# A two-layer decoder trunk: the first half's input and norm by quarters of tokens, the first group's rotated tiles first, value weights asked for later

## Chip, cores and metric

The kernel runs on 8 cores of one Trainium2 chip, each core on its own sequence of a batch of eight; the cores exchange nothing. The metric is the time of one execution in device microseconds of the slowest core. Three runs of the kernel before gave 2168.53 us as their median (2162.6 to 2170.31).

## What is computed

Two layers, each of three sub-layers with a norm ahead of and behind them. The change lies in the first sub-layer of the first layer:

```python
h = rms_norm(x, g_mix_pre[l])                     # x: 2048 tokens x 1024 channels
a_val, a_gate, b_x, b_gate, q, k, v = jnp.split(h @ w_in[l], IN_SPLITS, axis=-1)
y_a = conformer_conv_mixer(a_val, a_gate, ...)    # gated, conv of 31 taps, layer norm, silu
y_b = griffin_recurrent_mixer(b_x, b_gate, ...)   # conv of 4 taps, linear recurrence, gelu gate
y_c = dilated_attention_mixer(q, k, v, cos, sin)  # q and k rotated by position, three windows
y = jnp.concatenate([y_a, y_b, y_c], axis=-1) @ w_out[l]
x = x + rms_norm(y, g_mix_post[l])
```

with `rms_norm(x, g) = x * rsqrt(mean(x*x) + EPS) * g`. Attention to 256 memory tokens and a gated feed-forward with a conv of 3 taps follow.

## The kernel before

Everything is kept with channels on the 128 partitions and tokens along the row. Tokens come in two halves of 1024 (h = 0, 1) and four quarters of 512 (tb, or tq inside a half). x is held in XA and XB (`XH[0]`, `XH[1]`), 8 pieces of 128 channels each, f32; the normed halves in HA and HB (`HH`), bf16.

A norm goes through four engines. ScalarE squares a piece (`act_pre`, line 260) into a ring of four slots SQX, TensorE multiplies it with a matrix of 1/1024 (MEAN) and so sums over the channels into a PSUM bank (`pe_stat_x`, line 227), ScalarE takes the root as a logarithm and an exponential into RS (`act_root`, lines 239 and 243), and VectorE multiplies x, the gain and RS into HA (`dve_pre`, line 294). In the first norm of all, VectorE shares the squares (`dve_first`, line 274: the second quarter).

The input projection (`pe_project`) goes over groups g = 0, 1 and in them over quarters tq = 0, 1. A weight tile is 1024 x 128, so an output tile of 128 channels and 512 tokens is 8 matmuls (`pe_proj`, line 342). Ahead of a group stand its tiles b_x and b_gate for both quarters (32 matmuls), then the four rotation tiles of the first quarter (32), two value blocks of 128 tokens (`pe_v`, line 450, 16), the four rotation tiles of the second quarter, and two value blocks. After both groups come a_gate and a_val (64). Between value blocks a side task is stepped by `weave.tick()`: the sums of the second half's norm, 4 matmuls at each step.

VectorE turns the four rotation tiles of a quarter into rotated q and k (`dve_rope`, lines 603 and 609: four products with cos and sin, then a difference and a sum into a slot of STG), and SP copies each of them in 8 pieces to QT or KT (line 665). STG lies in the space of XA (first half) or XB (second half), so the first rotation waits until XA has been read (`stored`). The convolution's input UPB and the recurrence's input BX lie there too; VectorE's memset of UPB's edge (line 542) waits for all eight moves of the half.

Every engine has its queue in program order, written out by hand, with semaphores between them; there is no scheduler. Weight tiles go through a ring of four slots WS in the order of `Weights.order`. POOL asks for tile n once tile n - 4 has been used for the last time (`pool_feed`, line 371), which is its use for the second quarter of a half (`used=tq == 1`). POOL also asks for the value weights WV (line 617), in rows of 256 bytes, and the gate weights GW. SP asks for PAR, XA (line 1751), cos and sin (CSN, line 647) and, after a wait for a weight tile, for XB (line 652). All eight pieces of XB count on one semaphore, xin4.

Of the kernel before, what the change touches and what calls it, by code (L numbers as in the profile page):

```python
# [14 lines left out]
TB = 512  # L15
# [20 lines left out]
SEMAPHORES = ["setup_sp", "setup_pool", "masks", "xin0", "xin1", "xin2", "xin3", "xin4", "sqv", "xst0", "xst1", "xre0", "xre1", "consts", "full", "sq", "rs", "h", "x",  # L36
# [128 lines left out]
def program(nc, bk, wts, dr, sb, psum):  # L165
# [6 lines left out]
    UPB, STG, X4, TAPS, EYE, SGT, AC, BG, BX = (sb[n] for n in ("UPB", "STG", "X4", "TAPS", "EYE", "SGT", "AC", "BG", "BX"))  # L172
# [77 lines left out]
    def act_pre(act, nm):  # L250

        l, kind, h = nm
        for c in range(8):
            for tq in range(2):
                slot, prev = bk.take("sqx", 4, (nm, c, tq))
                if nm == FIRST and tq:
                    continue
# [8 lines left out]
    FIRST = (0, "mix_pre", 0)  # L266

    def dve_first(dve):

        for c in range(8):  # L270
            for w in bk.due("dve", x_made(FIRST, c), *([("sq_used", FIRST, c - 2, 1)] if c >= 2 else [])):
                dve.wait_ge(*w)
            x = XH[0][:, c, tbs(1)]
            dve.tensor_tensor(out=SQX[:, bk.slot("sqx", (FIRST, c, 1)), :], in0=x, in1=x, op=ALU.mult).then_inc(
                *bk.hit("sqv", ("sq", FIRST, c, 1)))

    def x_made(nm, c):

        l, kind, h = nm
        if kind == "mix_pre":  # L280
            return ("x_in", h, c // 2) if l == 0 else ("x", (l - 1, "ffn_post", h), c)
# [95 lines left out]
    def h_events(l, kind, tb):  # L377
        return lambda kc: [("h", l, kind, kc, tb // 2)]
# [31 lines left out]
    def pe_project(pe, weave, l, h):  # L410
        if l == 0 and h == 0:
            run(pe_stat_x(pe, (l, "mix_pre", 0)))
# [40 lines left out]
    def act_project(act, weave, l, h):  # L453
        if l == 0 and h == 0:
            run(act_pre(act, (l, "mix_pre", 0)))
# [63 lines left out]
    def dve_project(dve, weave, l, h):  # L519
        if l == 0 and h == 0:  # L520
            dve_first(dve)
            run(dve_pre(dve, (l, "mix_pre", 0)))
# [72 lines left out]

# [1370 lines left out]
```

## Time and profile before

| | |
|---|---|
| median of three runs | 2168.53 us (2162.6 to 2170.31) |
| the profiled execution | 2167.96 us |
| its span on the slowest core (core 6) | 2166.4 us |
| spans of the eight cores | 2149.2 to 2166.4 us, granted clock 0.969 to 0.977 |
| busy: TensorE, VectorE, ScalarE, GpSimd | 93%, 59%, 54%, 23% |
| chain that ended last | TensorE 73%, VectorE 9%, ScalarE 8%, issue 6%, DMA 2% |

The page comes from one execution on the slowest core. Busy time is summed per engine; the chain follows the work that ended last back through what released it, so an engine's share of the chain is time in which it, and nothing else, set the pace. PE is TensorE, PEld its weight loads, DVE VectorE, ACT ScalarE, POOL GpSimd, SP the queue that asks for most transfers. A "q" behind an engine's name is its instruction queue.

### The profile page before, as it was taken

To read this page: it belongs to the slowest core of one execution; us is meant where nothing else is said; L and a number is where in the kernel's file an instruction comes from. 1 tells how busy PE (TensorE), PEld (TensorE's weight loads), DVE (VectorE), ACT (ScalarE), POOL (GpSimd) and SP (SyncE) were. 2 spreads that over 40 slices of the span, in tenths; PEclk is the share of its full clock that TensorE was granted. 3 is DMA by queue.
4 is the path that set the end of the run, shared out by engine and by line. 5 is a ranking of instruction groups with operands and counts; after the bars stand their busy time and mean duration, and the time that the engine had idled before them with its cause. 6 is when DMAs were issued, how large, how long until landed. Compare 5 with 4: busy or idle time off the path is not lost.

```text
span 2166.4 us, 34363 instructions; the slowest of 8 cores (2149.2 to 2166.4 us)
## 1 busy us (share of the span) xinstructions
PE 2009.6 (93%) x12320; PEld 950.6 (44%) x12320; DVE 1271.4 (59%) x1297; ACT 1168.2 (54%) x1577; POOL 499.9 (23%) x530
## 2 busy tenths in 40 slices
PE   3989999999989999999989988999999999999995
PEld 1434555454434444444434445545543444444342
DVE  2567675463569732887066757746353986089703
ACT  2334887765555624665133468866665563265521
POOL 1112121200034521444011211111001443044410
PEclk9999999999999999999999989999999999999997
DMA  9567226651035643575467652456101465345643
GB/s 226 101 131 156 71 66 188 90 88 20 1 54 73 94 75 51 108 128 92 67 122 164 122 132 72 167 97 112 27 1 25 70 96 73 60 83 107 103 63 102
DMA packets 147108, 199.15 MB, mean 92 GB/s; under 512 B 59392, under 2 KB 82176, under 8 KB 146944
## 3 DMA queue, kind: packets, MB, share of 16 engines
q0 software_dynamic: 67168, 114.34, 35.8%
q1 hardware_dynamic: 62880, 78.42, 11.6%
q10 hardware_dynamic: 16896, 4.20, 0.9%
q8 instruction: 104, 1.70, 0.3%
q14 instruction: 60, 0.49, 0.1%
HBM read 272.99 MB, written 20.97 MB: 136 GB/s over the span
## 4 chain that ended last, share of the span: by engine, by line
PE 73%; DVE 9%; ACT 8%; issue 6%; DMA 2%; POOL 1%; SPq 1%; DVEq 0%; ACTq 0%; POOLq 0%
PE psum L353 24%; PE psum L1476 14%; PE psum L342 8%; PE psum L1317 5%; PE psum L1292 5%; PE psum L738 3%; PE psum L450 2%; PE psum L777 2%; PE psum L215 2%; PE psum L227 2%; PE psum L780 1%; PE psum L813 1%; DVE XA L315 1%; DVE HA L294 1%; PE psum L758 1%
## 5 line engine op out<-in xcount | busy, mean ns | idle before, releaser
L353 PE MATMUL psum<-HB,WS 128*128 128x512 bf16 x1408 | 310.6, 381 | 12.6 <-DVE GT L1533 9.9
L353 PE MATMUL psum<-HA,WS 128*128 128x512 bf16 x1408 | 310.7, 382 | 7.9 <-ACT RS L239 6.0
L1476 PE MATMUL psum<-G,WD 128*128 128x512 bf16 x1408 | 308.5, 379 | 0.0
L392 ACT ACTIVATE SQY<-psum 128x1024 bf16<-128x1024 f32 x96 | 98.3, 1024 | 354.4 <-PE psum L1476 250.4
L1574 POOL TENSOR_TENSOR G<-GT,UU 128x1024 bf16<-128x1024 f32 x88 | 217.4, 2470 | 203.8 <-ACT GT L1508 126.5
L1529 DVE SCALAR_TENSOR_TENSOR GT<-psum,PAR,GT 128x1023 f32<-128x1023 f32 x88 | 112.5, 1279 | 240.8 <-ACT GT L1498 240.4
L353 PEld LDWEIGHTS psum<-HB,WS 128*128 128x128 bf16 x1408 | 137.2, 98 | 183.0 <-issue 22.6
L353 PEld LDWEIGHTS psum<-HA,WS 128*128 128x128 bf16 x1408 | 137.5, 98 | 177.0 <-issue 15.8
L1476 PEld LDWEIGHTS psum<-G,WD 128*128 128x128 bf16 x1408 | 137.8, 98 | 166.1
L371 POOL DMA_DIRECT2D WS<-w_up x176 | 98.4, 559 | 465.0 <-PE psum L353 360.6
L861 ACT ACTIVATE PP<-psum 128x1024 bf16<-128x1024 f32 (+2 forms) x128 | 121.0, 952 | 27.4 <-PE psum L738 27.3
L1529 DVE SCALAR_TENSOR_TENSOR UU<-psum,PAR,UU 128x1023 f32<-128x1023 f32 x88 | 112.5, 1279 | 38.1 <-ACT UU L1498 37.6
L342 PE MATMUL psum<-HA,WS 128*128 128x512 bf16 x512 | 121.1, 396 | 13.7 <-DVE HA L294 8.2
L1317 PE MATMUL psum<-PM,BM 128*128 128x512 bf16 x512 | 120.1, 390 | 8.1 <-ACT DN L1398 6.9
L342 PE MATMUL psum<-HB,WS 128*128 128x512 bf16 x512 | 117.0, 389 | 10.2 <-DVE UPB L550 10.2
L1078 DVE TENSOR_TENSOR PP<-PP,MSK 128x1024 bf16<-128x1024 bf16 (+2 forms) x128 | 91.9, 724 | 52.0 <-ACT PP L861 50.8
L1533 DVE SCALAR_TENSOR_TENSOR GT<-psum,PAR,GT 128x1022 f32<-128x1022 f32 x88 | 112.8, 1282 | 9.5 <-DVE GT L1529 0.5
L1533 DVE SCALAR_TENSOR_TENSOR UU<-psum,PAR,UU 128x1022 f32<-128x1022 f32 x88 | 112.8, 1282 | 9.2
L305 DVE SCALAR_TENSOR_TENSOR HB<-HB,PAR,RS 128x1024 f32<-128x1024 f32 x24 | 30.2, 1278 | 147.9 <-ACT RS L243 147.9
L603 DVE TENSOR_TENSOR RT<-psum,CSN 128x512 f32<-128x512 f32 x128 | 80.5, 684 | 61.2 <-PE psum L342 61.1
L738 PE MATMUL psum<-QT,KT 64*128 64x128 bf16 (+1 forms) x1072 | 101.1, 309 | 16.5 <-ACT PP L861 8.0
L1498 ACT ACTIVATE UU<-psum,PAR 128x1024 f32<-128x1024 f32 (+1 forms) x88 | 106.3, 1208 | 0.0
(180 smaller groups left out, 3178.7 us busy)
## 6 DMA issues: line engine op xcount, KB each, us to landing
WS<-w_up POOLq DMA_DIRECT2D x176, 256.0 KB, 4.0
WD<-w_dn POOLq DMA_DIRECT2D x64, 352.0 KB, 4.6
WS<-w_in POOLq DMA_DIRECT2D x64, 256.0 KB, 5.1
VR<-vd SPq DMA_DIRECT2D x24, 512.0 KB, 4.5
XA<-xT SPq DMA_DIRECT2D x16, 512.0 KB, 11.0
XB<-xT SPq DMA_DIRECT2D x16, 512.0 KB, 14.6
WS<-w_out POOLq DMA_DIRECT2D x32, 256.0 KB, 4.5
WK<-w_mkv POOLq DMA_DIRECT2D x16, 512.0 KB, 10.4
```

Of the source, the lines that this page charges most:

```text
L342: mm = pe.matmul(ps[b], WS[:, s, kc, :], rhs(kc), start=kc == 0, stop=kc == 7)
L353: mm = pe.matmul(ps[b + tq], WS[:, s, kc, :], rhs(kc, tq), start=kc == 0, stop=kc == 7)
L371: pool.dma_start(out=WS[:, n % 4, :, :], in_=w_source(w)).then_inc(*bk.hit("ws%d" % (n % 4), ("w", w), by=16))
L738: mm = pe.matmul(ps[b + hh][:, c - nq:c], KT[rows(hh), p, keys], QT[rows(hh), p, queries], start=True, stop=True)
L861: act.activation(out=dst[:, :, 0:wd], in_=pair(bk.bank(tile)).rearrange("p (a t) -> p a t", a=2)[:, :, 0:wd], func=AF.Exp, scale=0.125).th ...
L1292: mm = pe.matmul(ps[b + tq], AM[:, dc, at:at + 128], HH[h][:, dc, tbs(tq)], start=dc == 0, stop=dc == 7)
L1317: mm = pe.matmul(ps[b + tq], BM[:, kc, 128 * oc:128 * oc + 128], PM[:, kc, tbs(tq)], start=kc == 0, stop=kc == 7)
L1476: mm = pe.matmul(ps[b + tq], WD[:, n % 3, i, :], G[:, gc, tbs(tq)], start=gc == 0, stop=gc == NGC - 1)
L1498: act.activation(out=out[:, 2 * h:HT], in_=psum[:, b * TB + 2 * h:b * TB + HT], func=AF.Identity, bias=par(l, "ffn_conv_b", cc), scale=par ...
L1529: dve.scalar_tensor_tensor(out=out[:, 1:HT], in0=psum[:, b * TB:b * TB + HT - 1], scalar=par(l, "ffn_conv_w", 3 * cc + 1), in1=out[:, 1:HT ...
L1533: dve.scalar_tensor_tensor(out=out[:, 2:HT], in0=psum[:, b * TB:b * TB + HT - 2], scalar=par(l, "ffn_conv_w", 3 * cc), in1=out[:, 2:HT], o ...
L1574: pool.tensor_tensor(out=G[:, gc, :], in0=conv_buf(gc, 0), in1=conv_buf(gc, 1), op=ALU.mult).then_inc(*bk.hit("g", ("g", l, h, gc)))
```

## The change

The first half of the first layer is treated apart. Its input comes in two quarters (`sp_first`), each with its own semaphores and its own norm: a bank, two SQX slots (even pieces squared by ScalarE, odd ones by VectorE) and half a slot width of RS. The four rotation tiles of group 0 are projected for the first quarter, then the second quarter's norm and rotation tiles, then b_x and b_gate, then four value blocks. The weight order of this one half starts with tiles 8 to 11. STG of this half moves to STGF, in the space of T2a. POOL waits for the second quarter's input before it asks for WV, and SP's wait ahead of XB is for weight tile 6 and no longer for tile 8.

```diff
-                self.order += [("in", l, h, i) for i in (4, 6, 8, 9, 10, 11, 5, 7, 12, 13, 14, 15, 2, 0, 3, 1)]
+                start = (8, 9, 10, 11, 4, 6) if l == 0 and h == 0 else (4, 6, 8, 9, 10, 11)
+                self.order += [("in", l, h, i) for i in start + (5, 7, 12, 13, 14, 15, 2, 0, 3, 1)]
...
+    FIRSTQ = [(0, "mix_pre", 0, tq) for tq in range(2)]
+
+    def pe_first_stat(pe, tq):
+        nm = FIRSTQ[tq]
+        tile = ("norm", nm)
+        b, emptied = bk.open_tile(tile, hold=True)
+        for c in range(8):
+            for w in bk.due("pe", ("consts",), ("sq", nm, c), *(emptied if c == 0 else [])):
+                pe.wait_ge(*w)
+            pe.matmul(ps[b], MEAN, SQX[:, 2 * tq + c % 2, :], start=c == 0, stop=c == 7).then_inc(
+                *bk.hit("full", ("sq_used", nm, c), *([("full", tile)] if c == 7 else [])))
+        bk.close_tile(tile)
+
+    def act_first(act, tq):
+
+        nm = FIRSTQ[tq]
+        for c in range(0, 8, 2):
+            for w in bk.due("act", ("x_in", 0, tq, c // 2), *([("sq_used", nm, c - 2)] if c else [])):
+                act.wait_ge(*w)
+            act.activation(out=SQX[:, 2 * tq, :], in_=XH[0][:, c, tbs(tq)], func=AF.Square).then_inc(*bk.hit("sq", ("sq", nm, c)))
+        act_root(act, nm, TB)
+
+    def dve_first(dve, tq):
+
+        nm = FIRSTQ[tq]
+        for c in range(1, 8, 2):
+            for w in bk.due("dve", ("x_in", 0, tq, c // 2), *([("sq_used", nm, c - 2)] if c > 1 else [])):
...
+            x = XH[0][:, c, tbs(tq)]
+            dve.tensor_tensor(out=SQX[:, 2 * tq + 1, :], in0=x, in1=x, op=ALU.mult).then_inc(*bk.hit("sqv", ("sq", nm, c)))
+
+    def dve_first_pre(dve, tq):
...
+            dve.scalar_tensor_tensor(out=HH[0][:, c, tbs(tq)], in0=XH[0][:, c, tbs(tq)], scalar=par(0, "g_mix_pre", c),
+                                     in1=RS[:, bk.slot("rs", nm), 0:TB], op0=ALU.mult, op1=ALU.mult).then_inc(
...
         for i, (g, tq) in enumerate(GROUPS):
-            if tq == 0:
+            first = l == 0 and h == 0 and g == 0
+            if tq == 0 and not first:
                 pe_tiles(pe, l, h, (("b_x", g, 4 + g), ("b_gate", g, 6 + g)))
+            if first and tq:
+                pe_first_stat(pe, 1)
...
+            if first:
+                if tq:
+                    pe_tiles(pe, l, h, (("b_x", g, 4 + g), ("b_gate", g, 6 + g)))
+                    for blk in range(4):
+                        pe_v(pe, l, blk)
+                        weave.tick()
+                continue
...
+                if l == 0 and h == 0 and i == 0 and qk:
+                    dve_first(dve, 1)
+                if l == 0 and h == 0 and i == 1 and qk == 0:
+                    dve_first_pre(dve, 1)
...
+    def staged(l, h):
+        return STG[h] if l or h else STGF
...
-        pool_feed(pool, wts.index[("in", l, 0, 4)] + 3)
+        pool_feed(pool, wts.index[("in", l, 0, 4 if l else 8)] + 3)
+        if l == 0:
+            for w in bk.due("pool", *[("x_in", 0, 1, i) for i in range(4)]):
+                pool.wait_ge(*w)
         pool.dma_start(out=WV.rearrange("p k (a c) -> p k a c", a=4), in_=dr["w_in"][l, 16:20].rearrange("a p k c -> p k a c")).then_inc(
...
+    def sp_first(sp, tq):
+        for c in range(8):
+            sp.dma_start(out=XH[0][:, c, tbs(tq)], in_=dr["xT"][c * 128:(c + 1) * 128, tbs(tq)]).then_inc(
+                *bk.hit("xin%d" % (5 * tq + c // 2), ("x_in", 0, tq, c // 2), by=16))
+
     def sp_project(sp, l, h):
         for tq in range(2):
+            if l == 0 and h == 0 and tq:
+                sp_first(sp, 1)
...
-            for w in bk.due("sp", ("w", ("in", 0, 0, 8))):
+            for w in bk.due("sp", ("w", ("in", 0, 0, 6))):
                 sp.wait_ge(*w)
...
-            for w in bk.due("act", ("full", tile), ("lam", l), *([("lru_out", l, 0)] if it else [])):
+            for w in bk.due("act", ("full", tile), ("lam", l), *([("lru_out", l, 0)] if it else moved(l, 0))):
...
-            for c in range(8):
-                sp.dma_start(out=XH[0][:, c, :], in_=dr["xT"][c * 128:(c + 1) * 128, hts(0)]).then_inc(
-                    *bk.hit("xin%d" % (c // 2), ("x_in", 0, c // 2), by=16))
+            sp_first(sp, 0)
...
+    put("STGF", [128, 4, 2, TB], BF16, t["T2a_at"])
```

TensorE's queue from its start, before: the sums of the norm, b_x and b_gate together with the first quarter's rotation tiles (64 matmuls), two value blocks, the second quarter's rotation tiles, and the second half's sums (4 at a time) between value blocks.

```order
L227 MATMUL psum<-SQX,MEAN 128x512 x16
L342 MATMUL psum<-HA,WS 128x512 x64
L450 MATMUL psum<-WV,HA 128x512 x16
L342 MATMUL psum<-HA,WS 128x512 x32
L450 MATMUL psum<-WV,HA 128x512 x8
L227 MATMUL psum<-SQX,MEAN 128x512 x4
L450 MATMUL psum<-WV,HA 128x512 x8
L227 MATMUL psum<-SQX,MEAN 128x512 x4
```

And now (L274 is a sum of the first half's norm, L228 one of the second half's, L371 a projection, L491 a value block):

```order
L274 MATMUL psum<-SQX,MEAN 128x512 x8
L371 MATMUL psum<-HA,WS 128x512 x32
L274 MATMUL psum<-SQX,MEAN 128x512 x8
L371 MATMUL psum<-HA,WS 128x512 x64
L491 MATMUL psum<-WV,HA 128x512 x24
L228 MATMUL psum<-SQX,MEAN 128x512 x4
L491 MATMUL psum<-WV,HA 128x512 x8
L228 MATMUL psum<-SQX,MEAN 128x512 x4
```

The rotation tiles of the first quarter stand first, the second quarter's sums behind them; the 64 are its rotation tiles and b_x, b_gate. The same 120 projection and value matmuls stand ahead of the second half's first sums in both.

SP's queue from its start, before, with what each waits for (s_ws2 is the semaphore of weight slot 2, s_rot that of a rotation):

```order
L1749 DMA PAR<-par 128x320 x2
L1751 DMA XA<-xT 128x1024 x8
L647 DMA CSN<-cos 128x512
L647 DMA CSN<-sin 128x512
L647 DMA CSN<-cos 128x512
L647 DMA CSN<-sin 128x512
L652 DMA XB<-xT 128x1024 [waits s_ws2]
L652 DMA XB<-xT 128x1024 x7
L665 DMA QT<-STG_61 32x512 [waits s_rot]
```

And now:

```order
L1808 DMA PAR<-par 128x320 x2
L691 DMA XA<-xT 128x512 x8
L706 DMA CSN<-cos 128x512
L706 DMA CSN<-sin 128x512
L691 DMA XA<-xT 128x512 x8
L706 DMA CSN<-cos 128x512
L706 DMA CSN<-sin 128x512
L711 DMA XB<-xT 128x1024 [waits s_ws1]
L711 DMA XB<-xT 128x1024 x7
L724 DMA QT<-STGF 32x512 [waits s_rot]
```

XA comes as 16 transfers of half the row length, with the first quarter's cos and sin between; XB and the moves behind it stand at the same place but behind the second filling of weight slot 1 instead of the first filling of slot 2.

VectorE's queue now, from the first squares:

```order
L294 TENSOR_TENSOR SQX<-XA 128x512 x4
L302 SCALAR_TENSOR_TENSOR HA<-XA,PAR,RS 128x512 x8
L652 TENSOR_TENSOR RT<-psum,CSN 128x512 x4
L658 TENSOR_TENSOR STGF<-RT 128x512 x2
L294 TENSOR_TENSOR SQX<-XA 128x512 x4
L652 TENSOR_TENSOR RT<-psum,CSN 128x512 x4
L658 TENSOR_TENSOR STGF<-RT 128x512 x2
L302 SCALAR_TENSOR_TENSOR HA<-XA,PAR,RS 128x512 x8
```

Before, eight squares, eight scalings of 1024 tokens and then the rotations stood there; now the second quarter's squares stand behind the first rotation and its scaling behind the second.

## Rows read from the trace of the kernel before

**Rows 1.** The page: busy time, share and instructions of each engine.
```profile
PE 2009.6 (93%) x12320; PEld 950.6 (44%) x12320; DVE 1271.4 (59%) x1297; ACT 1168.2 (54%) x1577; POOL 499.9 (23%) x530
```

**Rows 2.** The chain of waits, 0 to 170 us: start, length, what.
```profile
7.86 22.66 DMA XA<-xT
...
34.60 1.06 ACT RS L243
...
35.76 9.67 DVE HA L294 x8
...
119.96 6.73 DMA KT<-STG
```

**Rows 3.** The timeline, 0 to 90 us: start, length, engine, line, operation [idle before].
```profile
30.68 1.29 DVE L274 TENSOR_TENSOR SQX<-XA 128x512 bf16<-128x512 f32 x2 [2.79 <-DMA XA<-xT]
...
37.19 0.59 PE L342 MATMUL psum<-HA,WS 128*128 128x512 bf16 x1 [3.89 <-DVE HA L294]
...
48.50 0.15 PEld L342 LDWEIGHTS psum<-HA,WS 128*128 128x128 bf16 x1 [0.28 <-issue]
...
51.05 9.16 PEld L342 LDWEIGHTS psum<-HA,WS 128*128 128x128 bf16 x43 [0.27 <-issue]
...
57.36 1.89 DVE L603 TENSOR_TENSOR RT<-psum,CSN 128x512 f32<-128x512 f32 x3 [0.97 <-PE psum L342]
59.16 1.28 DVE L609 TENSOR_TENSOR STG<-RT 128x512 bf16<-128x512 f32 x2
...
62.52 0.58 ACT L470 CAST VS<-psum 128x512 bf16<-128x512 f32 x1 [7.99 <-PE psum L450]
...
65.26 1.66 ACT L260 ACTIVATE SQX<-XB 128x512 bf16<-128x512 f32 x3
...
72.63 1.03 PE L227 MATMUL psum<-SQX,MEAN 128*128 128x512 bf16 x4
...
75.22 1.22 PE L227 MATMUL psum<-SQX,MEAN 128*128 128x512 bf16 x4
```

**Rows 4.** Weight tiles asked for in 0 to 60 us; XA's last two pieces.
```profile
L371 POOL DMA_DIRECT2D WS<-w_in x6: 528/535/670, 1.6 to 54.3; - x6
DMA to landing us min/median/max: 3.7/11.0/17.5
...
L1751 SPq DMA_DIRECT2D XA<-xT x2: 648/693/738, 7.1 to 7.9; - x2
DMA to landing us min/median/max: 19.4/21.0/22.7
```

**Rows 5.** Transfer rate, 0 to 60 us in 40 slices.
```profile
GB/s 0 163 77 145 176 160 209 242 303 306 307 186 144 205 216 321 325 317 205 177 278 338 349 330 330 319 277 295 294 268 232 178 170 87 85 138 23 101 74 0
```

**Rows 6.** XB in the first 60 us: durations of issue, first and last start, landing.
```profile
L652 SPq DMA_DIRECT2D XB<-xT x8: 328/1387/4736, 17.0 to 29.7; - x8
...
DMA to landing us min/median/max: 16.3/18.5/21.1
```

**Rows 7.** WV: issues of the first 60 us; its landing in the second layer.
```profile
WV<-w_in POOLq DMA_DIRECT2D x1, 1024.0 KB, 49.4
...
DMA to landing us min/median/max: 11.1/11.1/11.1
```

**Rows 8.** Reloads of x later in the kernel: issue by time, last pieces, landing.
```profile
320.41 19.00 SPq L1186 DMA_DIRECT2D XA<-xT  x7
...
L1186 SPq DMA_DIRECT2D XA<-xT x1: 652/652/652, 324.0 to 324.0; - x1
DMA to landing us min/median/max: 11.2/11.2/11.2
...
L1186 SPq DMA_DIRECT2D XA<-xT x1: 328/328/328, 339.1 to 339.1; - x1
...
L1186 SPq DMA_DIRECT2D XB<-xT x2: 451/548/644, 346.8 to 347.5; - x2
DMA to landing us min/median/max: 11.2/12.1/13.0
```

More of the change, by code:

```diff
@@ L34 @@
 W_IN_EXT = 2560
-SEMAPHORES = ["setup_sp", "setup_pool", "masks", "xin0", "xin1", "xin2", "xin3", "xin4", "sqv", "xst0", "xst1", "xre0", "xre1", "consts", "full", "sq", "rs", "h", "x",
+SEMAPHORES = ["setup_sp", "setup_pool", "masks", "xin0", "xin1", "xin2", "xin3", "xin4", "xin5", "xin6", "xin7", "xin8", "sqv", "xst0", "xst1", "xre0", "xre1", "consts", "full", "sq", "rs", "h", "x",
               "y", "ynorm", "ws0", "ws1", "ws2", "ws3", "wv", "gw", "csn0", "csn1", "rope", "rot", "mv0", "mv1", "mv2", "mv3", "xf0", "xf1", "xf2", "vs", "vd0", "vd1",
@@ L171, in program @@
         sb[n] for n in ("WV", "VS", "GW", "CSN", "RT", "QT", "KT", "VR", "PP", "P2", "OS", "R2", "CA"))
-    UPB, STG, X4, TAPS, EYE, SGT, AC, BG, BX = (sb[n] for n in ("UPB", "STG", "X4", "TAPS", "EYE", "SGT", "AC", "BG", "BX"))
+    UPB, STGF, STG, X4, TAPS, EYE, SGT, AC, BG, BX = (sb[n] for n in ("UPB", "STGF", "STG", "X4", "TAPS", "EYE", "SGT", "AC", "BG", "BX"))
     UBS, US, T1S, T2S, T3S = (sb[n] for n in ("UBS", "US", "T1S", "T2S", "T3S"))
@@ L255, in act_pre @@
                 slot, prev = bk.take("sqx", 4, (nm, c, tq))
-                if nm == FIRST and tq:
-                    continue
                 for w in bk.due("act", x_made(nm, c), *[("sq_used", *key) for key in prev]):
@@ L280, in x_made @@
         if kind == "mix_pre":
-            return ("x_in", h, c // 2) if l == 0 else ("x", (l - 1, "ffn_post", h), c)
+            return ("x_in", 1, c // 2) if l == 0 else ("x", (l - 1, "ffn_post", h), c)
         return ("x", (l, {"mem_pre": "mix_post", "ffn_pre": "mem_post"}[kind], h), c)
@@ L377, in h_events @@
     def h_events(l, kind, tb):
+        if l == 0 and kind == "mix_pre" and tb < 2:
+            return lambda kc: [("hq", kc, tb)]
         return lambda kc: [("h", l, kind, kc, tb // 2)]
@@ L411, in pe_project @@
         if l == 0 and h == 0:
-            run(pe_stat_x(pe, (l, "mix_pre", 0)))
+            pe_first_stat(pe, 0)
         if h == 0:
@@ L454, in act_project @@
         if l == 0 and h == 0:
-            run(act_pre(act, (l, "mix_pre", 0)))
+            for tq in range(2):
+                act_first(act, tq)
         if h == 0:
@@ L520, in dve_project @@
         if l == 0 and h == 0:
-            dve_first(dve)
-            run(dve_pre(dve, (l, "mix_pre", 0)))
+            dve_first(dve, 0)
+            dve_first_pre(dve, 0)
         elif h == 0:
@@ L605, in dve_rope @@
         for ab in range(2):
-            before = [("moved", l, h, n - 4)] if n >= 4 else [("h", l, "mix_pre", 7, 1), *stored(l, h)] if h else stored(l, h)
+            before = [("moved", l, h, n - 4)] if n >= 4 else [("h", l, "mix_pre", 7, 1), *stored(l, h)] if h else stored(l, h) if l else []
             for w in bk.due("dve", ("rope", l, h, n, 2 * ab + 1), *before):
                 dve.wait_ge(*w)
-            dve.tensor_tensor(out=STG[h][:, slot, ab, :], in0=RT[:, 2 * ab, :], in1=RT[:, 2 * ab + 1, :],
+            dve.tensor_tensor(out=staged(l, h)[:, slot, ab, :], in0=RT[:, 2 * ab, :], in1=RT[:, 2 * ab + 1, :],
                               op=(ALU.subtract, ALU.add)[ab]).then_inc(*bk.hit("rot", ("rot", l, h, n, ab)))
@@ L665, in sp_project @@
                         sp.dma_start(out=(QT, KT)[qk][at:at + 32, 2 * g + hd // 2, tbs(2 * h + tq)],
-                                     in_=STG[h][32 * hd:32 * hd + 32, slot, ab, :]).then_inc(*bk.hit("mv%d" % slot, ("moved", l, h, n), by=16))
+                                     in_=staged(l, h)[32 * hd:32 * hd + 32, slot, ab, :]).then_inc(*bk.hit("mv%d" % slot, ("moved", l, h, n), by=16))
                 blk = 8 * h + 2 * i + qk
@@ L1774, in put @@
         t[name] = nc.alloc_sbuf_tensor_at(name, shape, dtype, offset=offset)[:]
+        t[name + "_at"] = offset
         return offset + n
```

10 lines of the change are left out of this document (4 added, 6 removed).

## The prediction

> **What bounds the kernel now.** I read the page first, then the chain of waits of the first 170 us, then the timeline of that stretch, then the transfers. Over the whole span TensorE is busy 93% [rows 1], so a gain has to come from the few places where it is not. The change touches the first of them. The chain from the start [rows 2] shows 22.66 us in which nothing is waited for but the last pieces of XA (7.86 to 30.5), then root, scaling and projection one behind the other: the exponential that ends the root (34.60), VectorE's scaling of 1024 tokens (35.76, 9.67 us for 8 pieces), and only from 45.4 a TensorE without gaps. It has finished 7 of the first 96 projection matmuls by then. The chain leaves TensorE again at about 106 for VectorE's rotations and SP's moves, whose last landing (6.73 us from 119.96) frees the space that the next values are written to.
>
> The reader sees three facts in the timeline [rows 3]. The last piece of XA has landed at 30.65 and the first projection starts at 37.19. At 48.50 the weight loads still come every 0.43 us (0.15 of work and 0.28 idle), 512 columns at the level of 1.2 GHz; from 51.05, 43 loads take 9.16 us, 0.216 us each, the level of 2.4 GHz. And the second half's norm has its first four sum matmuls at 72.63 and its second four from 75.22, ending 76.44. The page's own clock row reads full speed through all of it, so I go by the spacing.
>
> Transfers [rows 4 to 6]: the fourth weight tile was asked for at 3.3 and landed 17.5 us later, at 20.8; the last XA piece was asked for at 7.9 and landed 22.7 later, 30.6. XB is asked for from 17.0 and has landed at 50.8 (29.7 + 21.1), 22 us before TensorE needs it. WV takes 49.4 us beside all that and 11.1 us alone in the second layer.
>
> **The change part by part.** The profiled execution took 2167.96 us (span 2166.4), 0.6 under the median of the three runs, so the sum is made against 2168.0.
>
> *Input by quarters.* What must have landed before the first norm falls to PAR 0.33 MB, the four weight tiles 1.05 MB and half of XA 2.10 MB: 3.48 MB. The rate row [rows 5], added up in its slices of 1.5 us, reaches that at 18.3; the old tiles with the same bytes (weights and four pieces of XA) had landed at 20.8 [rows 4]. I take X0 = 20. It could be 18, since WV's short rows are no longer between, or much later if a row costs the same whatever its length (a rival below). CSN and the second quarter are 2.6 MB more, some 10 us at the 250 to 300 GB/s of the row, so X1 = 30, and nothing waits for it before X0 + 19.
>
> The Trainium skill (DMA: Bandwidth & Descriptors, on arbitration) has each engine drain a whole packet of one queue before it turns to the other. By that the order of the pieces would shift, the bytes before X0 would not; the sum stays the same.
>
> *Norm of 512 tokens.* Before, 6.5 us from landing to first projection. Halves of square pair, sums, logarithm, exponential (1.06) and first scaling (1.2) save about 2.5. First projection at M = X0 + 4.0 = 24. VectorE now makes a piece in 0.6, so 8 take 4.9. Then 24 matmuls: all fast 5.2, or 13 slow and 11 fast 8.0. I take 7.1, so the quarter's rotation tiles end at M + 12.
>
> *The second quarter's norm on TensorE.* It stands behind those tiles, and each engine has one SQX slot per quarter, so a square waits for the sum matmul before last. A round trip is about 0.62 + 0.25 + 0.2 = 1.1 us, three of them and the first pair: sums end at M + 16.1, VectorE's last square at M + 15.7. VectorE then first does the second rotation: four products (1.89 for three, so 0.63 each) and two sums 1.28, 3.8 in all [rows 3]. Scaling starts at M + 19.5, projection at M + 20.2, 8 paced matmuls end at M + 25. TensorE has idled 4 us and I charge the second tile at the slow level, 3.45: T1 = M + 28.5 = 52.5. Left alone TensorE would then run on: 72 matmuls (16 rotation, 32 b_x and b_gate, 24 values) at 0.216 are 15.6, and 1.1 for five still slow: the second half's sums at 69.2 instead of 72.6. That is a gain of **3.4 us**, all the change can give if nothing else is late.
>
> *What is late next: XB.* SP's wait before XB moves from the weight tile ("in",0,0,8), in flight at the start, to ("in",0,0,6), which POOL can only ask for when tile 9 has been used for the second quarter, at T1. A weight tile lands 3.7 us after being asked for in a quiet stretch (the least of six) [rows 4]; I take 4.1, so SP issues XB from 56.6, 40 us later than before. All eight pieces count on one semaphore, and ScalarE waits for all. How long eight take when the rings are otherwise free is seen later in the kernel [rows 8]: 7 pieces from 320.41, the last at 324.0 + 11.2 = 335.2, which is 14.8 us; and the reload of XB with two of XA, 10 pieces from 339.1 to 347.5 + 13.0 = 360.5, 21.4 us. Both are 2.1 us a piece, 17 for eight. So R = 56.6 + 17 = **73.6**, against 69.2.
>
> Behind R: ScalarE squares four slots (0.55 each, [rows 3]: 1.66 for three), casts a value tile (0.58) and squares four more, 5.0, and the second four sums end at R + 5.5 = 79.1 instead of 76.4. That is **+2.7 us**. From there on TensorE's row is the old one (64 projections, values, sums), and so are the root, the weave of the second half's scaling into the rotations, the moves and the wait before UPB's memset. That wait stays although STGF lies elsewhere, so I expect the shift to pass whole.
>
> *Hidden edits.* WV is asked for at X1 = 30 and lands by 42 [rows 7]; values are needed at about 62. Weight tiles 4 and 6 land at 53 and 57, for uses at about 57 and 60; without that cover one would cost 1 to 3. SP's moves of the first rotation stand behind XB and its wait, from about 64 instead of 60.5; four groups of eight take 20 us, to 84, and the fifth rotation comes at about 92. The moved wait on ScalarE's first gate stands 10 us behind landings that VectorE has already waited for. No table load is added.
>
> **Sum:** first quarter and norm −3.4 at the sums, XB's lateness +6.1: 2168.0 + 2.7 = **2170.7 us**, no change that can be measured. Its own range is 2163 to 2178: X0 ±2, clock ±2, the load 14 to 22 us.
>
> **Rivals.**
> (a) XB is in time. It needs a load under 12.6 us from the wait's end (69.2 − 56.6), or that much earlier a T1. For it: the rate row has stretches over 300 GB/s [rows 5]. Against it: both reloads at 2.1 us a piece [rows 8]. All of 3.4 comes, and up to 4 more if X0 is 18 and the clock stays up: 2164.6 down to 2160.
> The Trainium skill (HBM Reference, Specifications) puts an effective share of about 358 GB/s to each core. By it XB's 4.19 MB would be an estimated 11.7 us and the sum this rival; the reloads show 250 GB/s with issue and landing in.
> (b) The slower side: the load goes as the first one of the kernel did, eight XA pieces from 2.0 to 30.6 [rows 4], 28.6 us. The place is the second half's sums on TensorE. It speaks for it that weight tiles 5, 7, 12 and 13 are asked for in the same stretch and share the engines row by row; against it, that WV is gone by then. Price: R = 85.2, +14.3, 2182. From a load of 25 us on it is slower by over 0.5%.
> (c) Rows of 2 KB cost as much as rows of 4 KB. Then the 16 half pieces take as long as 16 whole ones, X0 stays near 30, and the shift is +2.7 + 10 = 2181. For it: in the first 20 us weight tiles of 2 KB rows and XA of 4 KB rows land together, row for row [rows 4]. Against it: the rate row rises and falls with what is moved.
> (d) The change does less than it says because the second norm ends later than its input: VectorE's first rotation may wait longer for a slow TensorE, 2 to 3 us. That is inside the forecast's range, 2173.
>
> **Chances.** Forecast with (d) 0.67; (a) 0.20; (b) 0.06; (c) 0.04; something I have not seen 0.03. About 0.5% (10.8 us) is what a measurement of this kernel tells from no change. (a) stays inside it, so faster has 0.04, mostly the unseen; slower 0.09 from (b), (c) and the upper edge; same 0.87. The range for 8 in 10: 2160 to 2180, low end (a) at its best, high end just short of (b) and (c).
>
> **What would show it.** The first squares' last pair at 20 rather than 30; first projection near 24; a hole of some 8 us in TensorE between 36 and 44 with eight sums in it; XB's issue at 55 to 58; its landing near 73; ScalarE's idle before the first square of XB ended by a transfer, and TensorE's idle before the second half's first sums some 4 us. If that idle is absent, (a) holds; if over 12 us, (b). The last move should land near 129 instead of 126.7. I would be wrong in kind if TensorE waited for WV, for a weight tile or for CSN in the first 80 us, or if the shift at 80 us were gone at 130.

## The result, and the profile after

| | before | after |
|---|---|---|
| median, seven runs each | 2168.53 us | 2183.22 us |
| ratio of the times | | 1.0068 [1.0049, 1.0086], +14.7 us |
| the profiled execution | 2167.96 us | 2178.18 us |
| its slowest core: span | 2166.4 us (core 6) | 2176.6 us (core 3) |
| mean span of its eight cores | 2157.0 us | 2172.6 us |
| UPB's memset, mean of the eight cores | 123.0 us | 137.3 us |

The kernel became slower by 0.7%, and its median lies outside the predicted range. Two of the seven executions of each kernel fell into a slower state, in which the cores of one die or of both run at a lower granted clock: every ratio in this document leaves such executions out, so a median can lie far above its ratio, and the median of the other five is 2164.4 us before and 2178.2 after. It is the size of the change that missed: +14.7 us, where +2.7 was forecast. The profiled executions alone understate it (+10.2), because the core of before that stood in them is the latest of its eight at UPB's memset (126.8 against a mean of 123.0). The means are the better measure: +14.3 us at the memset and +15.6 at the end. Nearly all of the loss is made in the first 140 us, and it is kept.

The page's first part, now:

```profile
PE 2008.8 (92%) x12320; PEld 948.0 (44%) x12320; DVE 1272.0 (58%) x1305; ACT 1170.0 (54%) x1579; POOL 498.9 (23%) x530
```

TensorE does the same work in the same busy time as in [rows 1]; its span has grown around it. The chain of waits from the start (start, length, what), against [rows 2]:

```profile
7.58 14.79 DMA XA<-xT
22.51 0.64 ACT SQX L284
...
56.05 3.69 DMA WS<-w_in
...
64.27 20.91 DMA XB<-xT
85.27 0.64 ACT SQX L259
86.25 1.93 PE psum L228 x4
...
133.08 4.89 DMA KT<-STGF
```

Three rows tell it. XA's part of the chain is shorter (14.79 from 7.58, where it was 22.66 from 7.86). In its place stands 3.69 us of a weight tile that SP waits for, and behind it 20.91 us of XB's last piece, which was nowhere on the chain before. The last move, at 119.96 + 6.73 = 126.7 before, has landed at 133.08 + 4.89 = 138.0.

The timeline of the same core, 15 to 95 us, against [rows 3]:

```profile
22.51 0.63 ACT L284 ACTIVATE SQX<-XA 128x512 bf16<-128x512 f32 x1 [1.58 <-DMA XA<-xT]
...
26.80 11.71 PE L371 MATMUL psum<-HA,WS 128*128 128x512 bf16 x32 [2.51 <-DVE HA L302]
...
42.97 0.38 PE L274 MATMUL psum<-SQX,MEAN 128*128 128x512 bf16 x1 [0.51 <-DVE SQX L294]
...
47.23 18.64 PE L371 MATMUL psum<-HA,WS 128*128 128x512 bf16 x64 [3.88 <-DVE HA L302]
...
56.05 0.53 POOL L400 DMA_DIRECT2D WS<-w_in  x1 [2.53 <-PE psum L371]
...
59.81 5.15 SPq L711 DMA_DIRECT2D XB<-xT  x8
...
65.70 5.34 PE L491 MATMUL psum<-WV,HA 128*128 128x512 bf16 x24
...
68.35 0.39 ACTq L523 DMA_DIRECT2D vd<-VS  x1
...
85.27 0.63 ACT L259 ACTIVATE SQX<-XB 128x512 bf16<-128x512 f32 x1 [15.27 <-DMA XB<-xT]
...
85.80 1.65 ACT L259 ACTIVATE SQX<-XB 128x512 bf16<-128x512 f32 x3
...
86.25 1.93 PE L228 MATMUL psum<-SQX,MEAN 128*128 128x512 bf16 x4 [15.21 <-ACT SQX L259]
...
87.98 2.47 PE L491 MATMUL psum<-WV,HA 128*128 128x512 bf16 x8
...
90.29 1.03 PE L228 MATMUL psum<-SQX,MEAN 128*128 128x512 bf16 x4
```

The first half goes as the prediction drew it. The first projection starts at 26.8 where it started at 37.2, and the hole with the eight sums lies between 38 and 47. Then TensorE runs out of work at 71.0 and waits 15.2 us for squares of XB. All cores show it: 14.2 to 16.3 us. The second half's second sums end at 91.3; they ended at 76.4.

XB's row in the same trace, then the queues of the stretch from XB's issue to its landing, 59 to 85 us (packets, MB, share of the 16 engines' time):

```profile
L711 SPq DMA_DIRECT2D XB<-xT x8: 328/595/873, 59.8 to 64.3; - x8
...
DMA to landing us min/median/max: 7.7/16.3/20.9
```

```profile
q1 hardware_dynamic: 1940, 4.74, 62.8%
q0 software_dynamic: 605, 1.08, 30.3%
q10 hardware_dynamic: 528, 0.13, 2.3%
```

q1 is SP's queue (XB and moves), q0 is POOL's (weight tiles), q10 ScalarE's (value blocks that are stored, vd). The engines are busy 95% of these 26 us, and a third of that goes to the other two queues. TensorE's clock in six windows of 4 us (PE, PEld, DVE, ACT, POOL busy with counts, granted clock, transfer share, GB/s), of which four:

```profile
68.00:72.00 4.00, 3.05 (x15) 1.16 (x12) 0.00 (x0) 0.86 (x2) 0.00 (x0) 1.00 0.93 157
72.00:76.00 4.00, 0.00 (x0) 0.00 (x0) 0.00 (x0) 0.00 (x0) 0.00 (x0) 0.94 1.03 264
76.00:80.00 4.00, 0.00 (x0) 0.00 (x0) 0.00 (x0) 0.00 (x0) 0.00 (x0) 0.50 1.04 356
...
88.00:92.00 4.00, 4.00 (x17) 1.68 (x16) 0.00 (x0) 3.06 (x7) 0.00 (x0) 0.86 0.33 66
```

While TensorE idles the granted clock falls to 0.50, the 1.2 GHz level, and what follows is slower. The first four sums take 1.93 us where the next four take 1.03, but that is mostly ScalarE's pace: its squares come 0.55 us apart (1.65 for three), and each sum needs its square. The value block behind them shows the price. Its eight matmuls take 2.47 us, where the same block took 1.89 before:

```profile
73.49 1.89 PE L450 MATMUL psum<-WV,HA 128*128 128x512 bf16 x8
```

So the clock adds about 0.6 us to the wait.

### The profile page after: what moved, and what is told of

It reads as the page before. It is cut to its first block, busy times and chain, and to the rows that moved or that the text cites. A ratio compares the mean times of both kernels' runs of the same rounds, so it can differ in the third digit from the quotient of the medians.

```text
span 2176.6 us, 34420 instructions; the slowest of 8 cores (2166.0 to 2176.6 us)
## 1 busy us (share of the span) xinstructions
PE 2008.8 (92%) x12320; PEld 948.0 (44%) x12320; DVE 1272.0 (58%) x1305; ACT 1170.0 (54%) x1579; POOL 498.9 (23%) x530
## 4 chain that ended last, share of the span: by engine, by line
PE 68%; DVE 8%; ACT 8%; issue 6%; DMA 4%; SPq 4%; POOL 1%; DVEq 0%; ACTq 0%; POOLq 0%
PE psum L382 23%; PE psum L1535 14%; PE psum L371 6%; PE psum L1376 5%; PE psum L1351 5%; PE psum L797 3%; SPq L724 2%; PE psum L836 2%; DMA WS<-w_up 2%; PE psum L216 2%; PE psum L228 1%; PE psum L872 1%; PE psum L839 1%; SPq L1258 1%; PE psum L491 1%
## 5 line engine op out<-in xcount | busy, mean ns | idle before, releaser
L382 PE MATMUL psum<-HB,WS 128*128 128x512 bf16 x1408 | 311.7, 382 | 14.9 <-DMA WS<-w_up 6.6
L371 PE MATMUL psum<-HA,WS 128*128 128x512 bf16 x512 | 122.2, 396 | 12.9 <-DVE HA L302 6.4
L371 PE MATMUL psum<-HB,WS 128*128 128x512 bf16 x512 | 117.5, 389 | 6.9 <-DVE UPB L596 6.7
```

The lines of the kernel that those rows point to most:

```text
L371: mm = pe.matmul(ps[b], WS[:, s, kc, :], rhs(kc), start=kc == 0, stop=kc == 7)
L382: mm = pe.matmul(ps[b + tq], WS[:, s, kc, :], rhs(kc, tq), start=kc == 0, stop=kc == 7)
```

## The experiments

Theory A: the wait that SP now makes before XB is the whole loss, and XB's load is slow because of what moves beside it. Theory B: the new order of the first half (norm, tiles, stores) costs in itself. Theory C: WV, asked for at another time, is what matters. Tile 4 is the weight tile that b_x needs, the first to be loaded behind the four rotation tiles; the kernel after asks for it behind WV. Each ratio is against the kernel before on the same chip. The wait (its range over the cores), the memset and the span come from the eight cores of one profiled execution; the last two are means. The three kernels without a ratio were run once or twice only.

| kernel | ratio [95%] | TensorE's wait for squares of XB | UPB's memset | mean span |
|---|---|---|---|---|
| before | 1 | none | 123.0 | 2157.0 |
| after | 1.0068 [1.0049, 1.0086] | 14.2 to 16.3 | 137.3 | 2172.6 |
| XB early | 1.0003 [0.9994, 1.0013] | none | 122.6 | 2154.4 |
| before, XB late | 1.0052 [1.0037, 1.0067] | 7.7 to 12.9 | 132.5 | 2162.9 |
| WV early | 1.0093 [1.0075, 1.011] | 14.0 to 16.3 | 139.8 | 2175.7 |
| moves behind XB | no ratio | 13.7 to 15.0 | 136.8 | 2169.4 |
| weights behind XB | no ratio | 7.2 to 10.2 | 131.2 | 2159.7 |
| both behind XB | no ratio | 6.7 to 9.8 | 130.7 | 2161.4 |
| XB in time, sums earlier | 1.0025 [1.0013, 1.0036] | none | 124.9 | 2156.7 |
| the same, WV early | 1.0026 [1.0008, 1.0045] | none | 121.9 | 2154.0 |
| XB in two parts | 1.0038 [1.0025, 1.0051] | 4.3 to 6.7 | 128.2 | 2162.4 |
| sums earlier, two parts | 1.0035 [1.0012, 1.0058] | up to 5.3 | 122.3 | 2155.3 |
| the same, WV early | 1.0011 [0.9993, 1.0029] | 5.1 to 6.8 | 124.7 | 2155.3 |
| second part behind the stores, WV early | 0.9979 [0.9961, 0.9997] | none | 116.4 | 2152.0 |
| second part behind the stores | 0.997 [0.9952, 0.9989] | none | 117.1 | 2146.8 |

### Is it the wait before XB?

The kernel after, with XB asked for as soon as the second quarter has landed:

```diff
-            for w in bk.due("sp", ("w", ("in", 0, 0, 6))):
+            for w in bk.due("sp", *[("x_in", 0, 1, i) for i in range(4)]):
```

> The changed kernel with one wait altered: SP asks for XB as soon as the second quarter of XA has landed (31.8 us in the trace of the changed kernel) and no longer after weight tile 6 (59.8). Theory A, XB's lateness is the whole loss: TensorE's 15.2 us of idle before the second half's first sums go, the second four sums end near 75 instead of 91.3 (76.4 before the change), and the time is that of the kernel before or up to 4 us under it, about 2165 to 2168. Theory B, the split norm and its order cost time of their own: it stays 5 us or more above the kernel before. Theory C, XB and WV take each other's share of the DMA engines as before the change: WV, asked for in the same moment, lands later than the 65.7 at which the first value block starts, and a new wait of TensorE for WV takes the place of the old one, several us.

Measured 2162.77 us, ratio 1.0003. The wait for XB is gone on all cores, and with it the loss. But 1.0003 is no gain either. The timeline of core 4, the slowest:

```profile
31.49 5.24 SPq L711 DMA_DIRECT2D XB<-xT  x8
...
63.88 8.44 PE L371 MATMUL psum<-HA,WS 128*128 128x512 bf16 x31 [6.53 <-DMA WS<-w_in]
```

TensorE waits for weight tile 4, which POOL asked for at 51.75 and which took 11.88 us. Five cores wait 0.9 to 6.5 us there, three do not. Those three reach the memset at 118.1, 118.2 and 123.2, and core 3 (0.9 us of wait) at 117.9, against the mean of 123.0 before; so the gain that the prediction promised from the earlier start is there, mostly, where the tile is in time. Why is it late? WV is ahead of it in POOL's queue, and its row on that core is:

```profile
L669 POOL DMA_DIRECT2D WV<-w_in x1: 2492/2492/2492, 32.0 to 32.0; - x1
...
DMA to landing us min/median/max: 28.4/28.4/28.4
```

WV landed at 60.4; tile 4 followed at 63.6. On the next slowest core WV landed at 56.2 and the tile at 61.1.

The other direction, the kernel before with XB behind a tile that is asked for late:

```diff
-            for w in bk.due("sp", ("w", ("in", 0, 0, 8))):
+            for w in bk.due("sp", ("w", ("in", 0, 0, 11))):
```

> The kernel before with one wait altered: SP asks for XB only when weight tile 11, the sixth of the order, has landed (near 58 us instead of 17). Input, norm and order are those of before. Theory A: XB lands 25 us later, near 83, TensorE needs it at 72.6, and the time rises by 10 to 15 us, to about 2180, by this wait alone. Theory B: the lateness explains only part, the time rises by less than 7. The opening of the kernel should change too: without XB behind them WV and the gate weights land well before the 53 us of before.

Measured 2172.87, ratio 1.0052. Core 3's timeline:

```profile
57.40 5.93 SPq L652 DMA_DIRECT2D XB<-xT  x8
83.31 0.63 ACT L260 ACTIVATE SQX<-XB 128x512 bf16<-128x512 f32 x1 [19.83 <-DMA XB<-xT]
...
84.30 1.93 PE L227 MATMUL psum<-SQX,MEAN 128*128 128x512 bf16 x4 [12.86 <-ACT SQX L260]
```

With the old order and the old norm, XB late alone costs 11.3 us. Together the two say that A's first half holds and B is out as the cause of the loss.

### WV

The kernel after without POOL's wait ahead of WV:

```diff
-        if l == 0:
-            for w in bk.due("pool", *[("x_in", 0, 1, i) for i in range(4)]):
-                pool.wait_ge(*w)
```

> The changed kernel without POOL's wait ahead of WV: WV is asked for at once, behind the four weight tiles. It tells what the later asking is worth for the first quarter. If WV's short rows take a share of the engines, the first quarter lands 2 to 4 us later than 22.5 and all that follows moves with it, XB's load included, so the time is 2 to 4 us above the changed kernel's. If they don't matter, nothing moves and the time is the changed kernel's, about 2183.

Measured 2181.57, ratio 1.0093. The first quarter's last squares hardly know of it:

```profile
22.70 0.63 ACT L284 ACTIVATE SQX<-XA 128x512 bf16<-128x512 f32 x1 [2.98 <-DMA XA<-xT]
```

22.70 against 22.51, though WV now shares the engines with XA and takes 38.4 us instead of 13.4. These are two single cores. As a mean of the eight, the first projection starts at 26.9 where after has it at 26.1. So WV's later time bought the first quarter 0.8 us, less than the 2 to 4 expected. XB is asked for 1.1 us later (60.1 against 59.0), and the memset comes 2.5 us later. The intervals of this kernel and of after overlap, so that its time differs isn't shown.

### What fills the load of XB

XB took 25.2 us from its first issue to the first square of it, as a mean of eight cores; the prediction had 17. Three kernels hold back what moved beside it: the moves of the first rotation, the weight tiles from 5 on (four of them), and both. The added waits, on SP and on POOL:

```diff
-                for w in bk.due("sp", ("rot", l, h, n, 0), ("rot", l, h, n, 1)):
+                for w in bk.due("sp", ("rot", l, h, n, 0), ("rot", l, h, n, 1), *([("x_in", 1, 0)] if l == 0 and h == 0 and n == 0 else [])):
...
-            for x in bk.due("pool", *([("w_used", wts.order[n - 4])] if n >= 4 else [])):
+            for x in bk.due("pool", *([("w_used", wts.order[n - 4])] if n >= 4 else []), *([("x_in", 1, 0)] if n == 6 else [])):
```

> The changed kernel, and SP issues the first rotation's moves only when all of XB has landed, so that none of their 32 transfers of 1 KB rows shares the queue with XB. XB took 25.4 us from its first issue to its last landing in the changed kernel, 17 in the prediction's reading of the reloads. If the moves take the difference, XB lands in 17 to 20 us here and the idle of TensorE falls from 15 to 7 to 10. If not, 24 to 26.

Measured 2177.68 in its one run; the load is 24.4 us, 0.9 less than in after. The moves are not it.

> The changed kernel, and POOL asks for weight tile 5 and all behind it only when all of XB has landed, so that three or four weight tiles of 256 KB in 2 KB rows are taken out of XB's load. TensorE needs them after the second half's sums, so holding them costs it little. If the weight tiles take the difference between 17 and 25.4 us, XB lands in 18 to 21 us here. If not, 24 to 26.

Its profiled execution took 2167.58, its other one 2195.77. The load is 18.7 us (17.4 to 19.9), 6.6 less. Core 7's timeline, and the queues over its load, 59 to 79 us:

```profile
59.48 7.01 SPq L711 DMA_DIRECT2D XB<-xT  x8
79.06 0.63 ACT L259 ACTIVATE SQX<-XB 128x512 bf16<-128x512 f32 x1 [9.35 <-DMA XB<-xT]
79.51 2.12 POOL L400 DMA_DIRECT2D WS<-w_in  x4 [23.22 <-DMA XB<-xT]
```

```profile
q1 hardware_dynamic: 1811, 4.65, 80.8%
...
q0 software_dynamic: 3, 0.00, 0.0%
```

> Both of these: moves and weight tiles wait for XB, so XB is alone but for the end of weight tile 6 and two stores of values. If what shares the engines makes the load long, it is 17 to 18 us, as the reloads later in the kernel. If it stays above 22 us with nothing beside it, the reading of the reloads was wrong for this place, and the reason is in the load itself.

Measured 2173.19 in its one run. The load is 18.0 us (16.9 to 19.5). On core 3:

```profile
58.51 4.22 SPq L711 DMA_DIRECT2D XB<-xT  x8
75.59 0.63 ACT L259 ACTIVATE SQX<-XB 128x512 bf16<-128x512 f32 x1 [6.93 <-DMA XB<-xT]
```

So the 17 us of the prediction are right for XB alone, to 1 us. The four weight tiles add 6.6, the moves 0.7 to 0.9. The two queue tables fit this: in after, POOL's queue held the engines for 30.3% of 26 us, 7.9 us, for 1.08 MB; with the tiles held back it held them for nothing.

### Can the early start be had without the price?

First, the wait for tile 4. On the kernel with XB early, the second quarter's squares go ahead of the first rotation (with all four SQX slots), its sums between rotation tiles 2 and 3, its scaling ahead of the second rotation:

```diff
-            if first and tq:
-                pe_first_stat(pe, 1)
...
+                if first and not tq and j == 2:
+                    pe_first_stat(pe, 1)
...
             dve_first_pre(dve, 0)
+            dve_first(dve, 1)
```

> The first of these with the second quarter's norm pulled forward: its eight sums stand between the second and the third rotation tile of the first quarter, it uses all four slots of squares, VectorE's squares stand ahead of the first rotation and its scaling ahead of the second. Theory A with the split's own cost in the order: the tile that T1 stands for ends near 50 instead of 56, the second half's sums come 5 to 6 us earlier than in the first of these, and if XB and WV have landed the time is 6 to 9 us under the kernel before, about 2160. If TensorE then waits for XB, WV or a weight tile, or the gain is lost at VectorE's rotations and SP's moves at the end of the half, it is that of the kernel before, 2165 to 2168.

Measured 2167.16, ratio 1.0025: no better than XB early alone, and slower than the kernel before. The order did what it should (weight tile 9 is used for the last time at 48.3 instead of 56.0), but weight tile 4 is then wanted earlier and comes later. The chain of core 6:

```profile
46.03 17.87 DMA WS<-w_in
```

All eight cores now wait for it, 4.9 to 13.1 us. Asked for at 46.03, it landed at 63.9; WV, asked for at 32.4, landed at 61.5.

The same without POOL's wait ahead of WV (the edit above):

> The reordered version with WV asked for at once, as in the kernel before. In the reordered version without it TensorE waited 12.9 us for weight tile 4, which POOL asks for behind WV: WV and XB shared the engines for 29 us, and the tile landed 18 us after it was asked for. With WV asked for at 3.8 it should have landed by 50, the tile should land in 4 to 6 us, and TensorE should wait for it no more than 2 us; the input's second quarter lands 2 to 3 us later, which costs up to 2. Expected: 5 to 8 us under the kernel before. If the tile is late again although WV has landed, the engines are full with XB and the gain is 0 to 3 us.

Measured 2171.44 as a median, ratio 1.0026. The wait for tile 4 shrinks to 0 to 8.4 us, 3 to 4.6 on most cores, and the memset comes 3 us earlier (121.9); the time does not differ. WV is no longer what holds the tile: it lands at 39.6 to 49.3, and on seven of the eight cores before the tile is even asked for at about 48. Still the tile takes 8.1 to 13.8 us, beside all eight pieces of XB. That is the case that the expectation put last: the engines are full with XB.

Second, XB in two parts of four pieces, each with a semaphore, the second asked for when weight tile 6 has landed, ahead of the third rotation's moves in SP's queue. On the kernel with XB early:

```diff
+    def sp_second(sp, part):
+        for c in range(4 * part, 4 * part + 4):
+            sp.dma_start(out=XH[1][:, c, :], in_=dr["xT"][c * 128:(c + 1) * 128, hts(1)]).then_inc(
+                *bk.hit(("xin4", "xin9")[part], *[("x_in", 1, 2 * part + i) for i in range(2)], by=16))
...
+                if l == 0 and h == 0 and n == 2:
+                    for w in bk.due("sp", ("w", ("in", 0, 0, 6))):
+                        sp.wait_ge(*w)
+                    sp_second(sp, 1)
```

> The changed kernel with XB in two parts of four pieces, each with a semaphore of its own: the first asked for when the second quarter of XA has landed, the second when weight tile 6 has landed. The last four pieces are needed some 20 us after the first four. Theory: with all eight pieces early, weight tile 4 stood behind them and WV and TensorE waited up to 6.5 us for it; with half of them WV and the first part land by 50, the tile lands in 4 to 6 us, and the opening's gain stays: 2 to 4 us under the kernel before. If the split norm and order give nothing, the time is that of the kernel before, as with all of XB early.

Measured 2171.94, ratio 1.0038. No core waits for tile 4, but there is a new wait. The chain and the timeline of core 6:

```profile
67.86 10.60 DMA vd<-VS
```

```profile
59.15 2.04 SPq L691 DMA_DIRECT2D XB<-xT  x4
...
78.54 0.59 ACT L512 CAST VS<-psum 128x512 bf16<-128x512 f32 x1 [6.95 <-DMA vd<-VS]
...
79.80 2.14 PE L228 MATMUL psum<-SQX,MEAN 128*128 128x512 bf16 x4 [5.96 <-ACT SQX L259]
```

ScalarE may not cast the third value block until the store of the first has landed, and the squares of XB stand behind that cast. The store, 128 KB in rows of 256 bytes, is asked for at 67.86 beside the second part of XB and takes 10.60 us.

Both ideas together (the two diffs above, one on the other), and that without POOL's wait:

> The same division of XB in the reordered version (second quarter's sums between the first quarter's rotation tiles, four slots). There TensorE waited 4.9 to 13.1 us for weight tile 4. Theory: the wait falls under 4 us, the second half's first sums come near 66 instead of 72.6 before the change, and the time is 4 to 7 us under the kernel before. Rival: the DMA engines have as many bytes to bring by then whatever their order, the wait for tile 4 falls only by the share of the half of XB, some 4 us, and the time is within 2 us of the kernel before.

> The reordered version with XB in two parts and WV asked for at once. WV takes its share before the second quarter of XA has landed, so that quarter is 2 to 3 us later, and weight tile 4 meets only half of XB: no wait for it over 2 us. 4 to 7 us under the kernel before if that is right; the one of this and the version without it that has the shorter sum of both waits is the faster.

Ratios 1.0035 and 1.0011. The first has mostly one wait or the other, by core: 2.9 to 5.9 us for tile 4 or 3.7 to 5.3 for the squares. The second has no wait for the tile and 5.1 to 6.8 for the squares on every core; its chain names the same store (10.68 us from 63.11 on core 5). With WV early and half of XB, tile 4 lands in 3.6 to 4.6 us. What was left to explain was the store beside the second part.

Third, SP asks for the second part when the second value block's store has landed:

```diff
-                    for w in bk.due("sp", ("w", ("in", 0, 0, 6))):
+                    for w in bk.due("sp", ("v_out", 0, 1)):
```

> The reordered version with WV asked for at once and XB in two parts, the second part now asked for when the store of the second value block has landed (about 68 us) and no longer when weight tile 6 has (about 52). In the version before it the store of the first value block, in rows of 256 bytes, took over 10 us beside the second part of XB; ScalarE's cast of the third block waited 7 us for it with the squares behind, and TensorE 5 to 7 us for those. Theory: store and squares come in time, TensorE waits under 2 us for either, the second half's first eight sums end near 70 instead of 76, and the time is 4 to 7 us under the kernel before, if the last four pieces land by 84 and do not hold ScalarE. Rival: the bytes have to come in any case, the wait only moves on to the last four pieces, and the time stays within 2 us of the kernel before.

> The same with WV asked for only when the second quarter of XA has landed. WV and the first part of XB then share the engines from 31 us, and weight tile 4, asked for at 46, stood up to 5.9 us behind them. Expected 1 to 3 us slower than the version with WV asked for at once. If it is the faster one, the first quarter gains more from WV's absence than tile 4 loses.

Measured 2160.18, ratio 0.9979, and 2157.46, ratio 0.997. Core 3 of the second:

```profile
53.23 8.43 PE L382 MATMUL psum<-HA,WS 128*128 128x512 bf16 x32 [2.63 <-DVE RT L662]
...
66.68 1.72 PE L228 MATMUL psum<-SQX,MEAN 128*128 128x512 bf16 x4
...
68.28 2.26 SPq L701 DMA_DIRECT2D XB<-xT  x4
...
69.96 1.03 PE L228 MATMUL psum<-SQX,MEAN 128*128 128x512 bf16 x4
...
80.30 0.63 ACT L259 ACTIVATE SQX<-XB 128x512 bf16<-128x512 f32 x1 [9.39 <-DMA XB<-xT]
```

The second half's sums stand at 66.7 and 70.0, where before had them at 72.6 and 75.2. The store of the first value block no longer holds ScalarE: what ScalarE waits for at 80.30 is the second part itself, 12.0 us after it was asked for, and TensorE has other tiles meanwhile. One core still waits 4.7 us for weight tiles. Both kernels beat the kernel before, by 0.2% and 0.3%. That the one with WV later would be the slower, by 1 to 3 us, as I expected, did not come out: their intervals overlap.

## Why the prediction was wrong

The predicted order of events is in the trace, but one size was wrong by a half, a second was short by 3 us, and a gain was counted that a next wait takes away.

| step | predicted | measured |
|---|---|---|
| first quarter landed, X0 | 20 | 22.4 |
| first projection, M | X0 + 4.0 | X0 + 4.4 = 26.8 |
| second quarter's sums end | M + 16.1 | M + 16.5 |
| weight tile 9 used, T1 | M + 28.5 = 52.5 | M + 29.2 = 56.0 |
| weight tile 6 | 4.1 | 3.7 |
| XB issued | 56.6 | 59.8 |
| **load of XB, L** | **17** | **25.4 (mean 25.2)** |
| end of second sums behind the landing | 5.5 | 6.1 |
| end of second sums | 79.1 | 91.3 |

The miss at the sums is 12.2 us: 3.2 from XB's issue, 8.4 from the load, 0.6 from what follows it.

*The load, the step that failed.* "Both are 2.1 us a piece, 17 for eight." One of the two readings is off. The group "x7" at 320.41 of [rows 8] is 19.00 us long, so its seventh piece is the one issued at 339.1: only six had landed by 335.2, which is 2.5 us a piece and 20 for eight. The second reload gives the 17, and XB alone took 18.0, in between. But this is not what failed. The reloads of [rows 8] stand where no weight tiles move; here four tiles were asked for inside the load. The text knew it: it used it to speak for rival (b), and weighed "that WV is gone by then" against it, without giving the tiles a price. The price was 6.6 us (weights held back: 25.2 to 18.7). It could have been read ahead: from 4 to 30 us of before, where XA's 4 KB rows move beside weight tiles and WV, the page's queues give POOL's queue 37.6% of the engines' time and SP's only 65.0%. The rival's threshold, a load of 25 us, was the right one and was met; the rival's chance of 0.06 was too small by far.

*X0.* Predicted from bytes and the rate row [rows 5]: 20. The old tiles with the same bytes had landed at 20.8 [rows 4], and the measured 22.4 is on that side. That "WV's short rows are no longer between" helped little: with WV early the first projection came 0.8 us later, as a mean of eight cores.

*The opening's gain of 3.4.* It was charged to the sums and is real where nothing takes its place: with XB early, three of the four cores that wait less than 1 us for tile 4 are at the memset 5 us ahead of the mean of before. On the others the wait for tile 4 eats it, which stood among the hidden edits with "that would cost 1 to 3". It cost up to 6.5, and up to 13.1 once the norm was earlier. In the changed kernel itself the tile was no wait, since WV had landed at 45.2, before XB began.

*That the shift passes whole.* Right: +14.9 at the sums, +14.3 at the memset, +15.6 at the end.

*The rivals.* (a) XB in time: out, TensorE waits on every core. (b) Slower through XB's load: right in place and mechanism, at +14.9 where it said +14.3, with the load at 25.4 instead of 28.6 and the issue 3.2 later; that its number came so close is luck, as these two misses cancel. (c) Rows of 2 KB as dear as 4 KB: out for XA, as the first quarter landed at 22.4 and not near 30. In 4 to 22 us SP's queue held the engines for 58.7% of the time to bring 2.48 MB, some 1210 rows of 2 KB at 0.14 us each; with XB alone it was 94.0% of 14 us for 4.05 MB, some 990 rows of 4 KB at 0.21. (d) VectorE later: the second scaling began at M + 19.5, as forecast.

The Trainium skill (HBM Reference, Specifications) gives each core about 358 GB/s. By it XB would have been in time. The measurement decides: alone, with the weights and moves held back, its 4.19 MB took 18.0 us with issue and landing, 233 GB/s.

## What to carry to other kernels

A load that a kernel hides is priced by its surroundings: take the time of the same load alone, then add the engines' time of what other queues ask for inside it. Here that is 18.0 and 7.9 us, against 25.2 measured, so the estimate is slightly high. When a load is moved out of a quiet time into a busy one, ask for it in parts with a semaphore each, and see which small store or tile ends up beside each part. The parts alone did not pay (1.0038, against 1.0003 with all of XB early); they did, together with the earlier sums, once the second part stood behind the stores (0.997). Starting one thing earlier was worth nothing here until the next item on each queue came earlier too: first XB, then weight tile 4 behind WV and beside XB, then the store of a value block, each hidden by the one before it.

## What the runs showed of the hardware

*A row of a weight tile costs at least as much engine time as an XB row of twice the length.* In 59 to 85 us of after, POOL's queue held the 16 engines for 30.3% to bring 1.08 MB, some 525 rows of 2 KB: 0.24 us a row. (The page's 605 packets include very short ones.) XB's 4 KB rows took 0.21 and XA's rows of 2 KB on SP's queue 0.14, as worked out above. Four tiles are 512 rows, 512 x 0.24 / 16 = 7.7 us, and holding them back gave 6.6. Why the same length costs more on POOL's queue than on SP's, no run here tells apart (source layout and queue both differ).

*A small store of short rows is slow because it waits, not because it works.* The first value store of after took 14.7 us to land, the quickest 2.0, while ScalarE's queue held the engines for 2.3% of 26 us, 0.6 us. With WV (1 MB in 256-byte rows) it is partly work: alone it took 13.4 us, and in 31 to 46 us of after POOL's queue held the engines for 85.5%. What it took beyond that, 28.4 us beside XB and 38.4 beside XA, is waiting. The Trainium skill (DMA: Bandwidth & Descriptors, Queues, rings and completion order) says that an engine takes its queues in turn. The trace agrees: XB's queue was full and the tiles, though asked for later, landed with a median of 11.8 us and not behind it.

*What stands ahead in a queue, and what moves beside it.* In every core of the kernel with XB early, tile 4 landed 1.8 to 4.9 us after WV, whose place in POOL's queue is ahead of it; in the kernel before, the first tile asked for behind WV landed about 2.2 us after it on each core. That the queue is served in order is read from these landings; a kernel with WV on another queue wasn't tried. WV is only part of the tile's delay. With the order changed, and counted from asking to landing, the tile took 10.6 to 18.0 us with WV late and all of XB beside it, 8.1 to 13.8 with WV early, 4.7 to 11.5 with WV late and half of XB, and 3.6 to 4.6 with WV early and half of XB.
